# Moving fifteen convolution taps and the channel norm to later rounds of a lockstep of triangular inverses

### What is the reference?

```python
def conformer_conv(pc, conv_w, conv_b, ln_g, ln_b):
    val, gate = jnp.split(pc, 2, axis=-1)
    u = val * jax.nn.sigmoid(gate)
    u = lax.conv_general_dilated(u, conv_w[:, None, :], ..., feature_group_count=CONV_WIDTH) + conv_b
    mu = jnp.mean(u, axis=-1, keepdims=True)
    var = jnp.mean(jnp.square(u - mu), axis=-1, keepdims=True)
    u = (u - mu) * lax.rsqrt(var + LN_EPS) * ln_g + ln_b
    return jax.nn.silu(u)

        o_rwkv = rwkv7_bidirectional(pr, ...)      # 6 heads of 64, a scan over 256 tokens, both ways
        x = x + jnp.concatenate([o_att, o_conv, o_rwkv], axis=-1) @ w_out[l]
        x = x + expert_choice_ffn(rms_norm_2(x, norm_ffn_g[l]), ...)
```

### What was edited?

Rounds 2 to 16 get one tap each instead of two, and rounds 17 to 21 get three each. The mean sum of the channel norm moves on TensorE from round 17 to 22, the variance sum from 19 to 23; the VectorE and ScalarE parts move to rounds 22 and 23. The eight tiles of `out_first`, two a round in rounds 23 to 26, are all put into round 26.

```diff
@@ tensor, side(i)
-                if i == 17:
-                    b = take("cv_mean")
-                    for c in range(3):
-                        pe.wait_ge(*at("cv_dve", ("tap", 30, c)))
-                    dot(b[:, 0:256], [(ones, CA[:, c, :]) for c in range(3)]).then_inc(*fin("cv_mean"))
-                elif i == 19:
+                if i == 19:
                     sa(0, 0)
                     sa(0, 1)
-                    b = take("cv_var")
-                    pe.wait_ge(*at("cv_sq", 0))
-                    dot(b[:, 0:256], [(ones, CSQ[:, c, :]) for c in range(3)]).then_inc(*fin("cv_var"))
...
                     sa(1, 1)
                     y(1, 0)
                     y(1, 1)
+                    b = take("cv_mean")
+                    for c in range(3):
+                        pe.wait_ge(*at("cv_dve", ("tap", 30, c)))
+                    dot(b[:, 0:256], [(ones, CA[:, c, :]) for c in range(3)]).then_inc(*fin("cv_mean"))
                 elif i == 23:
                     y_rest(1, 0)
                     y_rest(1, 1)
-                if 23 <= i < 27:
-                    out_first(2 * i - 46)
-                    out_first(2 * i - 45)
+                    b = take("cv_var")
+                    pe.wait_ge(*at("cv_sq", 0))
+                    dot(b[:, 0:256], [(ones, CSQ[:, c, :]) for c in range(3)]).then_inc(*fin("cv_var"))
+                if i == 26:
+                    for c in range(8):
+                        out_first(c)
@@ scalar, side(i)
-                if i == 18:
+                if i == 22:
                     ac.wait_ge(*at("cv_dve", "centred"))
                     act(CSQ, CA, ACT.Square).then_inc(*mark("cv_sq", 0))
-                elif i == 20:
+                elif i == 23:
                     root("cv_var", CR, None)
-                elif i == 22:
                     ac.wait_ge(*at("cv_dve", ("ln", 2)))
                     act(CSQ, CA, ACT.Tanh, scale=0.5).then_inc(*mark("cv_sq", 1))
@@ vector, side(i)
                 elif 2 <= i < 17:
-                    conv_tap(2 * i - 3)
-                    conv_tap(2 * i - 2)
-                if i == 18:
+                    conv_tap(i - 1)
+                elif 17 <= i < 22:
+                    for k in range(3):
+                        conv_tap(3 * i - 35 + k)
+                if i == 22:
                     dv.wait_ge(*full("cv_mean"))
...
-                elif i == 20:
+                elif i == 23:
                     mean_eps("cv_var", CR, 1.0 / 384, 1e-5)
-                elif i == 21:
                     inverse("cv_var", CR)
...
-                if 23 <= i < 27:
-                    out_first(2 * i - 46)
-                    out_first(2 * i - 45)
+                if i == 26:
+                    for c in range(8):
+                        out_first(c)
```

### Where does the old version spend its time?

The page is one execution under the profiler, slowest core; times in us unless marked ns, Lnnn a source line. Parts: engine busy times, 40 slices in busy tenths (PEclk is TensorE's granted clock), DMA queues, the critical chain, the costliest instruction groups (busy, mean ns, idle before and its releaser), DMA issues.

```text
span 1234.0 us, 17982 instructions
## 1 busy us (share of the span) xinstructions
PE 1015.3 (82%) x7950; PEld 707.8 (57%) x7950; DVE 470.9 (38%) x742; ACT 324.7 (26%) x504; POOL 98.6 (8%) x120
## 2 busy tenths in 40 slices
PE   6899999989899999998888998967665766666665
PEld 4599867678899999898776887511100210011012
DVE  3464233456666644578679444200000000000012
ACT  3423323333555433355333323100000000000001
POOL 0351200001000000101231030000000000000000
PEclk9799989998899999998899898986777677777778
DMA  8723456634345544442200077799999999999994
GB/s 356 297 87 119 156 222 256 220 151 156 131 171 183 194 171 173 169 171 103 103 3 3 2 282 298 299 421 422 421 422 422 421 421 421 423 421 421 421 422 181
DMA packets 43278, 312.62 MB, mean 253 GB/s; under 512 B 4800, under 2 KB 5056, under 8 KB 5696
## 3 DMA queue, kind: packets, MB, share of 16 engines
q1 hardware_dynamic: 42912, 310.15, 63.2%
q10 hardware_dynamic: 288, 1.31, 0.3%
HBM read 310.40 MB, written 1.05 MB: 252 GB/s over the span
## 4 chain that ended last, share of the span: by engine, by line
PE 45%; DMA 34%; DVE 11%; ACT 5%; issue 3%; SPq 1%; POOL 1%; DVEq 0%; ACTq 0%
PE bank L509 34%; DMA ring<-w_gu 11%; DMA arena<-w_ed 9%; DMA arena<-w_gu 7%; PE bank L525 4%; DVE arena L1713 3%; ACT half L1281 2%; DMA packt<-w_ed 2%; DMA ring<-w_ed 2%; DVE half L1705 2%; DMA ring<-w_gate 2%; PE bank L903 2%; PE bank L513 2%; DVE arena L1705 1%; ACT arena L1281 1%
## 5 line engine op out<-in xcount | busy, mean ns | idle before, releaser
L509 PE MATMUL bank<-half 128*128 128x256 f32 x3328 | 421.2, 289 | 11.5 <-DVE half L1705 5.9
L509 PEld LDWEIGHTS bank<-half 128*128 128x128 f32 x3328 | 413.4, 196 | 23.0 <-issue 13.6
L1281 ACT ACTIVATE arena<-bank 128x512 f32<-128x512 f32 (+4 forms) x196 | 92.4, 512 | 563.8 <-PE bank L513 310.7
L525 PE MATMUL bank<-arena 128*32 128x512 f32 x968 | 159.4, 754 | 80.6 <-DMA arena<-w_gu 49.9
L1705 DVE TENSOR_TENSOR half<-ring,half 128x2048 fp32r<-128x2048 f32 x66 | 151.5, 2299 | 152.9 <-ACT half L1281 152.9
L1281 ACT ACTIVATE half<-ring 128x2048 fp32r<-128x2048 f32 x66 | 125.7, 1908 | 96.0 <-PE bank L509 46.8
L525 PEld LDWEIGHTS bank<-arena 128*32 128x32 f32 x968 | 24.0, 120 | 200.6 <-DMA arena<-w_gu 117.7
L525 PE MATMUL bank<-ring,arena 128*32 128x512 f32 x592 | 99.8, 779 | 37.1 <-DMA ring<-w_gu 28.1
L1705 DVE TENSOR_TENSOR arena<-bank,arena 128x256 f32<-128x256 f32 (+2 forms) x76 | 38.2, 505 | 184.3 <-PE bank L509 183.1
L1710 DVE TENSOR_SCALAR arena<-arena 128x256 f32<-128x256 f32 (+1 forms) x21 | 8.5, 412 | 255.1 <-ACT arena L1281 255.1
L509 PE MATMUL bank<-arena 128*128 128x64 f32 (+2 forms) x432 | 73.8, 331 | 14.3 <-DVE arena L1845 6.3
(11 more groups left out here) (147 smaller groups left out, 663.3 us busy)
## 6 DMA issues: line engine op xcount, KB each, us to landing
arena<-w_gu SPq DMA_DIRECT2D x80, 1024.0 KB, 27.0
arena<-w_ed SPq DMA_DIRECT2D x40, 1024.0 KB, 27.0
ring<-w_gu SPq DMA_DIRECT2D x35, 1024.0 KB, 26.7
ring<-w_m SPq DMA_DIRECT2D x32, 1024.0 KB, 4.8
ring<-w_ada SPq DMA_DIRECT2D x23, 1024.0 KB, 5.7
ring<-w_win SPq DMA_DIRECT2D x18, 1024.0 KB, 4.8
ring<-w_ed SPq DMA_DIRECT2D x16, 1024.0 KB, 27.1
ring<-w_gate SPq DMA_DIRECT2D x8, 1024.0 KB, 4.9
```

The lines of the kernel that those rows point to most:

```text
L509: x = e.matmul(dst, l, r, start=start and j == 0, stop=stop and j == last)
L525: x = e.matmul(b[32 * q:32 * q + 32, :], left[q], wv[:, q, :], start=(k == 0), stop=(k == 7), tile_position=(0, 32 * q))
L1281: return e.activation(dst, src, func, bias=bias, scale=scale)
```

### How fast was the old version?

| | before |
|---|---|
| median of 3 runs | 1240.26 us |
| profiled execution: its own time, its span | 1235.8 us, 1234.0 us |
| PE busy | 1015.3 us (82%) |
| DVE busy | 470.9 us (38%) |
| ACT busy | 324.7 us (26%) |
| POOL busy | 98.6 us (8%) |
| chain that ended last | PE 45%, DMA 34%, DVE 11%, ACT 5%, issue 3% |
| convolution taps L1713 on DVE, 122 instructions of that form | mean 492 ns |

### What happened to the run time?

The kernel now needs 1.2% more time.

The changed kernel takes 1253.05 us (median of 4 runs, 1247.15 to 1262.15); the kernel before took 1240.2 us beside it (4 runs, 1239.72 to 1242.14). The ratio is 1.0116, 95% interval 1.0069 to 1.0162: slower by 9 to 20 us, where 3 us were forecast.

A forecast was written before the change was run, and what follows sets the result against it. VectorE was taken to bound the rounds, with TensorE setting the pace once taps left. Idle 8.7 us plus slow start 2 us minus gain 7.5 us gave about 3 us slower: 1243 us, range 1239 to 1247 us.

The forecast's parts named there:

- Direction and range: Whole kernel: 1243 us, about 3 us slower, range 1239 to 1247 us; chances 0.17 faster, 0.36 within 0.2%, 0.47 slower.
- The gain in the rounds: Rounds 2 to 16: about 5 us of TensorE waits and about 4 us of slow clock go; 7.5 of these 9 taken.
- The idle time before the output product: Before the eight out_first tiles: TensorE idles about 8.7 us while the channel norm's tail, about 13 us, is partly covered.
- The output product behind the idle time: The eight out_first tiles may begin at the lower clock, costing some 2 us more.
- the low clock counted only as a gain: Around 667 to 670 and 682 to 688 us: about 4 us of slow clock counted as gain.
- The expert loads: After the norm: the loads start later, but stop for the routing anyway, so no cost was counted.
- The fifteen taps put into rounds 17 to 21: Rounds 17 to 21: the returning taps mostly hide, since VectorE is half idle there.

### Why was the prediction wrong?

**The main cause.** The change buys about 10 us in the rounds and pays for it twice on TensorE. It puts the convolution's norm at the end of the recurrence, where nothing is left to do beside it, so TensorE stands idle for 9.06 us before the output product. And its clock falls to the lower level (granted clock 0.50, 1.2 GHz) twice: in the output product behind that idle time, and already in the recurrence, behind a wait of 1.58 us; the norm's two sums (about 1.5 us each) had stood just ahead of that place and just behind it. With the output product freed from the convolution (it multiplied other tiles in its place) the changed kernel took 1228.66 us against 1238.33 us for the kernel before; with idle products put into TensorE's two waits, and no useful work moved, it took 1237.3 us, some 14 us less than without them.

**Direction and range.** Slower was forecast and slower it was, but 12.85 us (by the interval 9 to 20) instead of about 3, and 1253.05 us lies above the range of 1239 to 1247 us.

**The gain in the rounds: right, sized too small.** I took 7.5 us of some 9. The rounds lost 11.0 us, 9.5 without the sum that left them. With fifteen taps simply left out the kernel took 1228.46 us, 9.9 us below the kernel before, so the gain was real and reached the end.

**The idle time before the output product: right.** I forecast 8.7 us from the durations of the norm's steps; the trace shows 9.06 us, ended by the GpSimd product. With the norm late and the taps in their old rounds the wait was 9.07 us again, and the kernel took 1256.64 us.

**The output product behind the idle time: right, somewhat low.** I put 2 us on its start at the lower clock; the eight tiles took 20.48 us instead of 17.48, 3.0 more. Filling the idle time with eighteen idle products brought them back to 17.53 us beside the same loads.

**The step that failed: the low clock counted only as a gain.** I read the low clock of the kernel before (0.50 from 682 to 686 us) as a cost of its waits which the change would remove, and treated the norm's sums as work that moves at no price. The quicker rounds met a fall of the clock of their own. Compare the six kernels with one tap a round, between the first product of step 17 of the inverses and the first product of the chunk states. The three with neither sums nor idle products there (the changed kernel, the one with the output product freed, the one with idle products only before the output product) took 14.29, 13.75 and 13.78 us, at 0.50 behind the wait of 1.58 us. The two with three idle products in that wait took 9.72 us each, at 1.00, and the one with the sums in their old rounds (fifteen taps left out) 10.76 us, at 1.00. That fill in the wait holds the clock is thus shown; that the sums had been such fill is argued from one kernel, since no run put a sum back while the taps came late. The late taps don't end the wait: ScalarE does, and it evicts without a gap from 682.28 to 687.46 us. In the changed kernel that is 5.0 us more than before, the sums left out, and 1.7 us more (10.8 less the wait of 9.06) in the states behind it. Neither term, 6.7 us together, stood in my sum. Three idle products in that wait alone brought the kernel to 1241.11 us, 2.1 us above the kernel before.

**The sum as the runs show it.** In the profiles -9.5 + 5.0 + 1.7 + 9.06 + 3.0 gives +9.3 us from the change, near the lower edge of the measured interval of 9 to 20. Of these the clock's are 3.0 in the output product and 6.7 before it; idle products in one wait and in the other were worth some 3 and some 7 us. The rest of the 18.1 us by which the two profiled spans differ lies where nothing was changed: 5.3 us before the rounds, and 3.7 us between the output product's first part and the experts, where the profiles of six other kernels show 42.7 to 44.6 us against 40.67, also the one that differs from the kernel before by nothing but the missing taps. The first differs from profile to profile, from 613.4 to 620.2 us over the eight. The second is the clock again: behind waits of 2.17 and 1.1 us for VectorE that both kernels have, the 96 products of 128 columns of the output product's second part took 13.22 us (0.50 from 756 to 760 us) against 10.88 us, and 12.51 us with nothing changed but the missing taps. So it isn't the change that brings this fall; how often the kernel before is spared it, its one profile can't say. What carries the median from 9.3 to 12.85 us stays open: the changed kernel has only four runs, and the slow stretch lasts longer in some executions than in others.

**The rest held.** The expert loads began 13 us later (730.87 instead of 717.70 us) and cost nothing: from the first expert product to the end both kernels take 456.4 to 456.6 us. The fifteen taps put into rounds 17 to 21 made no wait of TensorE that its timeline shows: from 684 to 722 us it lists only the 1.58 us for ScalarE.

**Long waits and short ones.** Behind the wait of 9.06 us the output product began at the lower clock (0.50 in the first 5.1 us). The Trainium skill, on the page "TensorE: Matmul & The Clock Gate", section "Why this matters for your kernels", advises against idle gaps between bursts of matmuls in the middle of a kernel, since the clock then falls back; the trace agrees. The stretch after step 17 goes beyond what that advice covers: there the wait was 1.58 us, and the clock stayed at 0.50 through windows in which TensorE counted as busy for 4.00 of 4.00 us.

### What carries over to other kernels?

Before moving a small piece of work out of a stretch, ask what it fills there: a matmul that stands beside a wait may be holding the clock, and without it the work behind may be slower by more than the piece took. A chain of small steps over three engines should start while the matrix engine still has work that doesn't need its result; put behind the last such work, what that work doesn't cover is exposed (here 9.06 us), and what follows can start at the lower clock. When a change frees one engine, read the next engine's waits and its clock in the profile, and test with idle products whether the clock or the wait is the price.

### What did the runs show of the hardware?

- The granted clock fell behind short waits and stayed down while TensorE counted as busy without a gap: in the changed kernel it was 0.50 from 690 to 702 us, and 48 products of 64 columns took 10.03 us instead of 5.57 us at the upper level. Three idle products of 256 columns (1.56 us) in the wait before them were enough to avoid it in both kernels that had them.
- One kernel's runs differ by far more than I had assumed from the first three: the kernel before ranged from 1230.56 to 1248.12 us over 25 runs. Such differences are seen from the very start: the same sixteen matmuls took 3.72 us in the profile of the kernel before (from 16.23 us) and 6.77 us in that of the changed kernel (from 17.31 us), long before the programs differ.
